# Linear-attention trunk: all outputs of a head group in one cluster of small matmuls

### What is the reference?

```python
z = rmsnorm(x) @ w_in                      # q, k, v, gates of both groups
att = where(causal, q' @ k'.T, 0)          # retention: times a decay matrix
o = att @ v + q' @ s                       # per head, chunk by chunk
s = decay * s + k''.T @ v                  # the state carried on
y = x + concat(norm(o_gla) * silu(g), norm(o_ret) * silu(g)) @ w_out
```

### Which lines change?

In kinds 1 and 2 slot 11 (19) now has the scores of the second pair, then the values of all four tiles, then the query-states of all four. Slot 12 (20) has no cluster of these any more. The second pair has banks of its own (those that its scores were in) and a mask buffer of its own: the first group's is the gate buffer `la`, the second group's is the key buffer `k_n`, which GpSimd sets to zero first. ScalarE copies both pairs in its slot 12 (20). Some waits move along.

```diff
-        a_two = (tmp[...], la[...])
+        a_tmp, a_la = (a[:, :, :].rearrange("p j (h n) -> p j h n", h=HEADS) for a in (tmp, la))
+        k_flat = k_n[:, :, :].rearrange("p t c -> p (t c)")
+        a_two = ((a_tmp, a_la), (a_la, k_flat.rearrange("p (j h n) -> p j h n", j=2, h=HEADS)))
...
-        SC_TWO, OUT_TWO = (ATT, OB), (ST, X)
+        SC_TWO, OUT_TWO = (ATT, OB), ((ST, X), (ATT, OB))
...
 # GpSimd
                         if w == 14:
...
+                            pool.wait_ge(o_ps.sem, o_ps.at(n, 4))
                             pool.memset(la[:, :, :], 0.0).then_inc(a_zero.sem, 1)
+                        if kind > 0 and w == 18:
+                            pool.wait_ge(st_ps.sem, st_ps.at(n, 8))
+                            pool.memset(k_flat, 0.0).then_inc(k_zero.sem, 1)
...
 # TensorE, sample_outputs
-                        if g == 0:
-                            pe.wait_ge(att_sb.sem, att_sb.at(n, 4))
-                        else:
-                            pe.wait_ge(o_sb.sem, o_sb.at(n, 4))
+                        pe.wait_ge(o_sb.sem, o_sb.at(n, 4))
...
-                    def outputs_pair(g, j):
-                        pe.wait_ge(att_sb.sem, att_sb.at(n, 4 * g + 2 * j + 2))
-                        if j == 1:
-                            pe.wait_ge(o_sb.sem, o_sb.at(n, 4 * g + 2))
-                        elif g == 0:
+                    def outputs_all(g):
+                        if g == 0:
                             pe.wait_ge(sret_sb.sem, sret_sb.at(n, 4))
                         else:
                             pe.wait_ge(sgla_sb.sem, sgla_sb.at(n, 8))
-                        for t in (2 * j, 2 * j + 1):
+                        for t in range(TPB):
+                            if t % 2 == 0:
+                                pe.wait_ge(att_sb.sem, att_sb.at(n, 4 * g + t + 2))
                             for p in range(2):
                                 for hh in range(2):
                                     h, c = 2 * p + hh, 256 * (t % 2) + 128 * p
-                                    pe.matmul(OUT_TWO[hh][:, c:c + 128], a_two[g][:, t % 2, h, :], v_n[...], ...)
-                        for t in (2 * j, 2 * j + 1):
+                                    pe.matmul(OUT_TWO[t // 2][hh][:, c:c + 128], a_two[g][t // 2][:, t % 2, h, :], v_n[...], ...)
+                        for t in range(TPB):
...
-                                    i = pe.matmul(OUT_TWO[hh][:, c:c + 128], q_two[g][...], s[...], ...)
-                        i.then_inc(o_ps.sem, 2)
+                                    i = pe.matmul(OUT_TWO[t // 2][hh][:, c:c + 128], q_two[g][...], s[...], ...)
+                            if t % 2 == 1:
+                                i.then_inc(o_ps.sem, 2)
...
                             if w in (11, 19):
-                                outputs_pair(g, 0)
                                 scores_pair(g, 1)
-                            if w in (12, 20):
-                                outputs_pair(g, 1)
+                                outputs_all(g)
...
 # ScalarE
-                        if kind > 0 and w in (12, 13, 20, 21):
+                        for j in (0, 1) if kind > 0 and w in (12, 20) else ():
...
 # VectorE, scores_pair
-                        if j == 1:
-                            vec.wait_ge(o_ps.sem, o_ps.at(n, 4 * g + 2))
```

More of the change, by code:

```diff
@@ L109, in build @@
         a_gla = la[:, 0, :].rearrange("p (h n) -> p h n", h=HEADS)
-        a_two = (tmp[:, :, :].rearrange("p j (h n) -> p j h n", h=HEADS), la[:, :, :].rearrange("p j (h n) -> p j h n", h=HEADS))
+        a_tmp, a_la = (a[:, :, :].rearrange("p j (h n) -> p j h n", h=HEADS) for a in (tmp, la))
+        k_flat = k_n[:, :, :].rearrange("p t c -> p (t c)")
+        a_two = ((a_tmp, a_la), (a_la, k_flat.rearrange("p (j h n) -> p j h n", j=2, h=HEADS)))
         s_ret = sb("s_ret", [128, 256])
@@ L201, in build @@
         a_zero = Count(sem("a_zero"), 1)
+        k_zero = Count(sem("k_zero"), NBLK - 1)
         sgla_sb, cc_sb = Count(sem("sgla_sb"), 9), Count(sem("cc_sb"), 1)
@@ L458, in turn_keys @@
                     sp.wait_ge(st_ps.sem, st_ps.at(n, 4 * g))
+                    if g == 0:
+                        sp.wait_ge(o_ps.sem, o_ps.at(n, 0))
                 for p in range(2):
@@ L825, in unit_slot @@
                                 pe.wait_ge(s_v.sem, s_v.at(l, V_MIX))
-                                pe.wait_ge(att_sb.sem, att_sb.at(n, 8))
+                                pe.wait_ge(o_sb.sem, o_sb.at(n, 8))
                             if u == 7:
@@ L879, in sample_outputs_t @@
                         pe.wait_ge(s_v.sem, s_v.at(l, V_SN[g]))
-                        pe.wait_ge(s_v.sem, s_v.at(l, V_SO[0])) if g else pe.wait_ge(att_sb.sem, att_sb.at(n, 8))
+                        pe.wait_ge(s_v.sem, s_v.at(l, V_SO[0])) if g else pe.wait_ge(o_sb.sem, o_sb.at(n, 8))
                         for c in range(4):
@@ L1028, in outputs_pair @@
                                     h, c = 2 * p + hh, 256 * (t % 2) + 128 * p
-                                    pe.matmul(OUT_TWO[hh][:, c:c + 128], a_two[g][:, t % 2, h, :], v_n[:, t, 128 * h:128 * h + 128], start=(t % 2 == 0 and p == 0), stop=False, skip_group_check=True)
-                        for t in (2 * j, 2 * j + 1):
+                                    pe.matmul(OUT_TWO[t // 2][hh][:, c:c + 128], a_two[g][t // 2][:, t % 2, h, :], v_n[:, t, 128 * h:128 * h + 128], start=(t % 2 == 0 and p == 0), stop=False, skip_group_check=True)
+                        for t in range(TPB):
                             s = s_ret if g == 0 and t == 0 else s_at[:, t, :]
@@ L1034, in outputs_pair @@
                                     r, c = slice(64 * hh, 64 * hh + 64), 256 * (t % 2) + 128 * p
-                                    i = pe.matmul(OUT_TWO[hh][:, c:c + 128], q_two[g][r, p, TOK * t:TOK * t + TOK], s[r, 128 * p:128 * p + 128], start=False, stop=(t % 2 == 1 and p == 1), skip_group_check=True)
-                        i.then_inc(o_ps.sem, 2)
+                                    i = pe.matmul(OUT_TWO[t // 2][hh][:, c:c + 128], q_two[g][r, p, TOK * t:TOK * t + TOK], s[r, 128 * p:128 * p + 128], start=False, stop=(t % 2 == 1 and p == 1), skip_group_check=True)
+                            if t % 2 == 1:
+                                i.then_inc(o_ps.sem, 2)
                     def state_update(g, t):
@@ L1224, in body @@
                             act.wait_ge(or_out.sem, or_out.at(n, 64))
-                        if kind > 0 and w in (12, 13, 20, 21):
-                            g, j = w // 20, w - (20 if w >= 20 else 12)
-                            act.wait_ge(o_ps.sem, o_ps.at(n, 4 * g + 2 * j + 2))
+                        for j in (0, 1) if kind > 0 and w in (12, 20) else ():
+                            act.wait_ge(o_ps.sem, o_ps.at(n, 4 * (w // 20) + 2 * j + 2))
                             o8 = o_n[:, 2 * j:2 * j + 2, :].rearrange("p t (i h n) -> p (t i) h n", i=2, h=2)
                             for hh in range(2):
-                                i = nc.scalar.activation(o8[:, :, hh, :], OUT_TWO[hh][:, :].rearrange("p (a n) -> p a n", a=4), ACT.Copy)
+                                i = nc.scalar.activation(o8[:, :, hh, :], OUT_TWO[j][hh][:, :].rearrange("p (a n) -> p a n", a=4), ACT.Copy)
                             i.then_inc(o_sb.sem, 2)
@@ L1531, in scores_pair @@
                             apart()
-                            vec.wait_ge(a_zero.sem, a_zero.at(n, 1))
-                        if j == 1:
-                            vec.wait_ge(o_ps.sem, o_ps.at(n, 4 * g + 2))
+                            if j == 0:
+                                vec.wait_ge(a_zero.sem, a_zero.at(n, 1))
+                            else:
+                                vec.wait_ge(k_zero.sem, k_zero.at(l, n % NBLK))
                         for hh in range(2):
@@ L1537, in scores_pair @@
                                 m4 = rmask[:, :].rearrange("p (i h n) -> p i h n", i=2, h=2)[:, :, hh, :]
-                                i = vec.tensor_tensor(a_two[0].rearrange("p j (i h) n -> p j i h n", h=2)[:, :, :, hh, :], SC_TWO[hh][:, :].rearrange("p (j i n) -> p j i n", j=2, i=2),
+                                i = vec.tensor_tensor(a_two[0][j].rearrange("p j (i h) n -> p j i h n", h=2)[:, :, :, hh, :], SC_TWO[hh][:, :].rearrange("p (j i n) -> p j i n", j=2, i=2),
                                                       m4.unsqueeze(1).to_broadcast([128, 2, 2, TOK]), ALU.mult)
                             else:
-                                i = vec.copy_predicated(a_two[1].rearrange("p j (i h) n -> p (j i) h n", h=2)[:, :, hh, :],
+                                i = vec.copy_predicated(a_two[1][j].rearrange("p j (i h) n -> p (j i) h n", h=2)[:, :, hh, :],
                                                         gmask[:, :].unsqueeze(1).to_broadcast([128, 4, TOK]), SC_TWO[hh][:, :].rearrange("p (a n) -> p a n", a=4))
```

### Where does the old version spend its time?

The page is one execution under the profiler, slowest core; times in us unless marked ns, Lnnn a source line. Parts: engine busy times, 40 slices in busy tenths (PEclk is TensorE's granted clock), DMA queues, the critical chain, the costliest instruction groups (busy, mean ns, idle before and its releaser), DMA issues.

```text
span 1658.1 us, 26373 instructions
## 1 busy us (share of the span) xinstructions
PE 1640.4 (99%) x9802; PEld 1355.3 (82%) x9802; DVE 1069.3 (64%) x2390; ACT 618.5 (37%) x1166; POOL 839.1 (51%) x645
## 2 busy tenths in 40 slices
PE   7999999999999999999999999999999999999998
PEld 5888878888888887888878888788888888878887
DVE  6844576768764575547855366767887557784474
ACT  4523444233342343423453234342343424442342
POOL 4443645645445454454544445456544555554455
PEclk9999999999999999999999999999999999999999
DMA  7445656666445564467643666566764376553654
GB/s 270 102 136 144 174 205 176 195 199 209 169 112 151 155 197 135 120 159 162 194 138 94 162 144 198 153 183 183 190 192 136 119 170 156 176 171 100 143 154 142
DMA packets 389136, 268.19 MB, mean 162 GB/s; under 512 B 290704, under 2 KB 293136, under 8 KB 389008
## 3 DMA queue, kind: packets, MB, share of 16 engines
q1 hardware_dynamic: 315136, 131.99, 31.4%
q10 hardware_dynamic: 73872, 134.51, 25.6%
HBM read 219.34 MB, written 47.07 MB: 161 GB/s over the span
## 4 chain that ended last, share of the span: by engine, by line
PE 97%; DMA 1%; DVE 1%; ACT 0%; issue 0%; SPq 0%; ACTq 0%; POOLq 0%; POOL 0%
PE bank L757 84%; PE bank L1029 3%; PE bank L1035 2%; PE bank L1013 1%; PE bank L991 1%; PE bank L842 1%; PE bank L970 1%; PE bank L723 1%; PE bank L974 1%; PE bank L783 1%; PE bank L1046 0%; PE bank L949 0%; DMA xn<-in_x_t 0%; PE bank L831 0%; DMA w_stage<-in_w_slots 0%; DVE h_lo L373 0%
## 5 line engine op out<-in xcount | busy, mean ns | idle before, releaser
L277 POOL TENSOR_TENSOR w_lo<-w_stage,w_hi 128x512 fp32r<-128x512 f32 x344 | 478.2, 1410 | 461.3 <-ACT w_hi L270 461.2
L757 PE MATMUL bank<-h_hi,w_hi 128*128 128x512 f32 x1024 | 407.6, 398 | 0.5 <-DVE h_lo L373 0.3
L757 PE MATMUL bank<-h_lo,w_hi 128*128 128x512 f32 x1024 | 399.2, 390 | 0.0
L757 PE MATMUL bank<-h_hi,w_lo 128*128 128x512 f32 x1024 | 399.0, 390 | 0.0
L270 ACT ACTIVATE w_hi<-w_stage 128x512 fp32r<-128x512 f32 x344 | 200.0, 624 | 480.0 <-PE bank L757 422.7
L757 PEld LDWEIGHTS bank<-h_hi,w_hi 128*128 128x128 f32 x1024 | 192.1, 188 | 51.7 <-issue 8.6
L277 POOL TENSOR_TENSOR w_lo<-ss,w_hi 128x512 fp32r<-128x512 f32 x112 | 150.1, 1358 | 160.6 <-ACT w_hi L270 160.6
L757 PEld LDWEIGHTS bank<-h_hi,w_lo 128*128 128x128 f32 x1024 | 192.2, 188 | 41.0
L757 PEld LDWEIGHTS bank<-h_lo,w_hi 128*128 128x128 f32 x1024 | 192.3, 188 | 37.3
L757 PE MATMUL bank<-w_hi,m_hi 128*128 128x512 f32 (+1 forms) x520 | 201.5, 387 | 0.3 <-DVE region L1806 0.3
L757 PE MATMUL bank<-w_hi,h_hi 128*128 128x512 f32 x512 | 200.9, 392 | 0.0
(11 more groups left out here) (225 smaller groups left out, 2193.2 us busy)
## 6 DMA issues: line engine op xcount, KB each, us to landing
w_stage<-in_w_slots ACTq DMA_DIRECT2D x344, 256.0 KB, 3.5
ss<-in_w_slots ACTq DMA_DIRECT2D x112, 256.0 KB, 4.0
region<-in_x_prompt SPq DMA_DIRECT2D x32, 512.0 KB, 4.6
out_o_rows<-region SPq DMA_DIRECT2D x64, 256.0 KB, 2.6
v_b<-in_w_slots ACTq DMA_DIRECT2D x56, 256.0 KB, 3.1
region<-out_o_rows SPq DMA_DIRECT2D x192, 64.0 KB, 3.2
xn<-in_x_t SPq DMA_DIRECT2D x16, 512.0 KB, 7.5
out_k_rows<-region SPq DMA_DIRECT2D x32, 256.0 KB, 3.4
```

Of the source, the lines that this page charges most:

```text
L277: pool.tensor_tensor(w_lo[:, r, c], stage(h), w_hi[:, r, c].bitcast(f32), ALU.subtract).then_inc(lo_done, 1)
L757: i = pe.matmul(dst, x, y, start=(s == 0 and kk == 0 and c == 0), stop=(s == 3 and kk == 1 and c == 2), skip_group_check=True)
```

### What were the times without the change?

| | before |
|---|---|
| median of 3 runs | 1659.56 us (1659.26 to 1659.97) |
| profiled execution | 1659.92 us, span 1658.1 us |
| TensorE busy | 1640.4 us (99%) |
| VectorE busy | 1069.3 us (64%) |
| GpSimd busy | 839.1 us (51%) |
| ScalarE busy | 618.5 us (37%) |
| granted TensorE clock | 1.0 in all slices |
| chain that ended last | PE 97%, of it L757 (the weight products) 84%; L1029 3%, L1035 2%, L1013 1% |

### Did it help?

New time over old: 1.0118, so slower.

The changed kernel took 1678.58 us (median of 4 runs, 1678.0 to 1679.22) against 1659.41 us before: a ratio of 1.0118 (95% interval 1.0106 to 1.0130), slower by 19 us. The profiled execution took 1678.0 us with a span of 1676.2 us, 18.1 us longer than before.

The account below looks back on a forecast made before the run. TensorE was taken to bound the kernel everywhere. About 0.25 us saved in each of ten clusters, little in blocks 1 and 5 and no added wait made 2.5 to 3 us less: 1657.0 us, range 1654.4 to 1660.0.

Parts of the forecast that it names:

- The time is what leaves TensorE's stream, less any wait that is put in: Whole kernel: TensorE, busy 99% of the span, bounds it, so the gain is its removed time less added waits.
- the term for waits: Waits that the change puts into TensorE's stream; the forecast sum of 2.5 to 3 us less subtracted none.
- the sentence on the copies: ScalarE's later evictions of the outputs were said to feed nothing that TensorE soon needs; no time was given.
- Merging saves about 0.25 us for each cluster: Moving twelve second clusters into the first ones saves about 0.25 us for ten, little in blocks 1 and 5.
- an exit: End of a cluster of small products, where TensorE goes on to a 512-column product: about 0.2 us saved each.
- a change from values to query-states: One such switch in TensorE's stream goes with each merged cluster, estimated to save 0.1 us.
- one from scores to values: A new switch inside the merged cluster on TensorE, expected to cost some 0.1 us.
- The mask just fits: VectorE's second mask is done 2.40 or about 2.6 us after scores start; TensorE has other work until 2.8 us.
- The strongest danger named: VectorE's mask release reaches TensorE late, each cluster stalls about 0.6 us: 1663.5 us; chance of slower 0.06.
- The zeroing of the key buffer on GpSimd has a slot to spare: GpSimd's zeroing of the key buffer for the second group's mask has a slot or more to spare.

### Why was the prediction wrong?

The prediction was 1657.0 us (1654.4 to 1660.0); measured were 1678.6 us against 1659.4 before.

The main cause of the loss is a new backlog of VectorE. Before the change, 3 us of small matmuls stood between slot 12 (20) and the next slot. While TensorE did them, VectorE read the four banks that the slot had filled (the scaling of queries and keys behind slot 12, the gates behind slot 20). With the second cluster merged away these reads fall later against the next slot, and the norms of the first pair of tiles, which stand behind them in VectorE's queue, start 1.4 us behind that slot's start, where they used to start 1.5 us ahead of it. In a variant of the changed kernel whose cluster finishes the first pair of tiles before the second, putting the norms ahead of the reads took the time from 1682.5 to 1665.2 us and TensorE's waits for VectorE from 12.8 to 0.3 us. In the changed kernel itself the same move took it from 1678.6 to 1669.1 us.

- **The time is what leaves TensorE's stream, less any wait that is put in; the mask was the one wait worked out, and the later copies of the outputs were said to feed nothing that TensorE soon needs.** This is the step that failed: the term for waits was put at nothing. It looked for waits inside the cluster, and not at what VectorE does while TensorE works through the cluster that was to go. VectorE is busy almost without a gap from the cluster to slot 24, and had two idle times of about 2 us behind that. The delay grew on the way: 3.0 us at the norms, 5.0 us at the mixing, because a pair of GpSimd's splits of the weights, itself pushed back, then ran right ahead of the next pair, and both ran beside VectorE's last norms (four of them took 5.06 us, not 3.04). TensorE met it at slots 17, 24, 25 and 27: 13.0 us of waits, and 3.4 us for two stretches at 1.2 GHz, half the full clock. That the outputs come later was not the cause of these waits: with the first pair's outputs ready 1.9 us earlier the three largest sums of them stayed at 5.8, 4.8 and 1.8 us. But the sentence on the copies was wrong by itself too: with nothing but a later copy of the first pair the kernel before the change took 1665.5 us, with 6.6 us of waits.
- **Merging saves about 0.25 us for each cluster, 2.5 to 3 us in all.** Mis-sized: by the slots it saves 0.03 us in ten of the twelve and costs 0.19 in the two with sample outputs behind them. The prediction's own terms (0.2 for an exit, 0.1 for a change from values to query-states, less 0.1 for one from scores to values) add up to 0.2, not 0.25, and one term is missing, the entry from weight products (128 rows) into scores (64 rows). Each change between these heights costs about 0.19 to 0.20 us in the traces, whichever way it goes, half of it on either side: from values to query-states a step is 0.205 us for 0.112 and one is 0.206 for 0.105; from scores to values they are 0.202 for 0.105 and 0.213 for 0.112. Two changes go and two come. Four orders of the same products fit this count: four changes in both parts before and four in the changed cluster, the same time to 0.03 us; six in each of the variants with scores, values, query-states in turn, and 0.36 to 0.39 us more. The Trainium skill has on the page "TensorEngine Tiling (Array Packing)", section "Tiling Modes", that a change of tiling mode drains TensorE; the traces agree, with that 0.39 us for two more changes.
- **The mask just fits.** Right: forecast 2.4 us from the start of the scores for the first group and 2.6 for the second, measured 2.50 (507.82 to 510.32) and 2.57 (561.89 to 564.46), with values that need it at 2.98, and no stall. The strongest danger named, 1663.5 us (its own terms give 1663.8) by a stall of 0.6 us in each cluster, was the wrong one.
- **The zeroing of the key buffer on GpSimd has a slot to spare.** Right: with the second mask buffers and zeroings kept but the clusters split again the kernel took 1664.8 us, of which the order of the cluster explains 4.7 us, and no wait of TensorE behind the first block was longer than 0.4 us.

What stays open: what GpSimd's overlap is worth in time by itself. It makes 2.0 of the 5.0 us of delay at the mixing, but moving two of its operations behind a split gave 1680.2 us and only moved the overlap.

### What carries over to other kernels?

Side work placed between two stretches of the bound engine is also the time in which the other engines read out the first stretch. Before taking it away, follow the next engine's queue from the banks it reads to the next thing the bound engine wants from it, add up its slack there, and ask which work stands behind those reads. Where small matmuls of different heights are merged, count the changes of height, the one at the entry too, and not the clusters.

### What did the runs show of the hardware?

- Some of VectorE's operations in SBUF wait for GpSimd's. Four norms of 128x128 took 0.87 us with no split beside them, 3.04 us beside two splits of 1.27 us, and 5.06 us beside four; operations of 128x4 with two inputs went from 0.16 to 1.30 and 1.21 us. It looks as if one gets in for each GpSimd operation that ends (5.06 is four times 1.27). Others don't wait: four operations of statistics took 0.87 us from 574.26 us on, inside a stretch of splits from 574.22 to 576.76, as they did with no split beside them (in the variant with the norms first). The Trainium skill says in "GPSIMD Engine Reference", section "Key points", that GpSimd shares its SBUF interfaces with VectorE, and that VectorE's instructions in a two-port mode or with two SBUF inputs contend for them. The traces agree for the operations with two inputs, with these numbers; that the norms run in such a mode no run here shows.
- A wait of 2.4 to 2.6 us on TensorE may be followed by a stretch of 3.4 us at half clock, or not: in the changed kernel's trace those in the sixth (2.40 us) and seventh blocks (2.61 us) are, those in the second (2.40 us) and fourth (2.60 us) are not. Each such stretch cost 1.6 to 1.75 us on top of its wait.
- A change between 64-row and 128-row matmuls in float32 cost about 0.19 to 0.20 us either way.
- ScalarE's and VectorE's work can start 2 us earlier and change nothing, when a queue behind it waits for something else: with the cluster finishing its first pair of tiles first, the statistics started 2.2 us earlier against slot 21 (7.4 us ahead of it, not 5.2), and the norms' start stayed the same to 0.01 us.
